# First projections of a recurrent block: strip pairs by seven half-size block products instead of eight

## The edit

In blocks 1 to 9 two strips of one kind are taken together as a pair, two pairs in a block. For the K tiles 0 to 7, the weights of a pair are a 2 x 2 arrangement (two strips by two groups of four K tiles: a11, a12, a21, a22) and the inputs another (two groups of K tiles by two token halves). Their product is formed with seven block products of 12 matmuls each in place of eight, in the manner of Winograd's form of Strassen's algorithm. K tiles 8 to 15 are multiplied as before. GpSimd forms four sums of weight blocks for every pair, and once four differences of inputs; ACT and DVE split each of them into high and low parts. The product that several outputs share is copied out of PSUM three times a pair by ACT (`keep`), and DVE adds the parts. Squares move from DVE to ACT, the loops over the blocks are unrolled, and PSUM banks are assigned anew. The room of the gated result now holds differences and sums, so that its tiles are written to DRAM block by block and read back in the last block.

The diff, cut to its core:

```diff
         WSX, _ = sb("WSX", [P, 2, 2, UT, P], F32R, offset=U_AT + 32 * TOK * 4)
         NRM, _ = sb("NRM", [P, TOK], offset=U_AT + 32 * TOK * 4)
+        XT, _ = sb("XT", [P, 3, 2, KQ, HALF], F32R, offset=Y_AT + 4 * TOK * 4)
+        SUMS, _ = sb("SUMS", [P, 4, KQ, P], offset=Y_AT + 16 * TOK * 4)
+        WSS, _ = sb("WSS", [P, 2, 2, KQ, P], F32R, offset=U_AT + 36 * TOK * 4)
+        SNAP, _ = sb("SNAP", [P, 4, HALF], offset=QS_AT)
+        XD0, _ = sb("XD0", [P, 2, KQ, HALF], offset=Y_AT + 16 * TOK * 4)
+        XD1, _ = sb("XD1", [P, 2, KQ, HALF], offset=T_AT + 8 * 572 * 4)
...
+        def pair(i, q):
+            return 8 * i + 4 * q, 2 * (i - 1) + q
+        def c_bank(q, j, h):
+            return (PS[:, 0] if j == 0 else (PS, Z)[q][:, 1])[:, h, 0:HALF]
+        A_BANK = Z[:, 0, 0, 0:HALF]
+        def gate_bank(n, first):
+            return Z[:, n % 2] if first else (PS[:, 1], PS[:, 0], PS[:, 1], Z[:, 1])[n]
+        def y_at(kt):
+            return (kt + 4) % KR
...
+            def load_block(i):
+                for q in range(2):
+                    m, p = pair(i, q)
+                    col = q * RNN + i * BLK
+                    for u in range(2):
+                        for s in range(2):
+                            if u:
+                                sp.wait_ge(w_sum, DIFFS + 4 * p + 4 - s)
+                            load_unit(m + 2 * u + s, s, w_in_a[:, u * UT:(u + 1) * UT, col + s * P:col + (s + 1) * P])
+                        if q == 0 and u == 0:
+                            load_gates(i, False)
...
+            pool.wait_ge(s_low, DIFFS)
+            for p in range(PAIRS):
+                m = 8 + 4 * p
+                if p:
+                    pool.wait_ge(s_low, DIFFS + 4 * p)
+                for slot in range(2):
+                    pool.wait_ge(unit_in[slot], 16 * (m // 2 + 1))
+                a11, a12, a21, a22 = (raw[:, r, k * KQ:(k + 1) * KQ] for r in range(2) for k in range(2))
+                pool.tensor_tensor(SUMS[:, 0], a21, a22, ALU.add).then_inc(w_sum, 1)
+                pool.wait_ge(w_sum, DIFFS + 4 * p + 1)
+                pool.tensor_tensor(SUMS[:, 1], SUMS[:, 0], a11, ALU.subtract).then_inc(w_sum, 1)
+                pool.tensor_tensor(SUMS[:, 2], a11, a21, ALU.subtract).then_inc(w_sum, 1)
+                pool.wait_ge(w_sum, DIFFS + 4 * p + 2)
+                pool.tensor_tensor(SUMS[:, 3], a12, SUMS[:, 1], ALU.subtract).then_inc(w_sum, 1)
             for n in range(4):
                 add_square(n, n % 2, 1, n == 0)
...
+            def product(z, w, x, first, last, done):
+                for c in range(KQ):
+                    w_hi, w_lo = w(c)
+                    x_hi_, x_lo_ = x(c)
+                    pe.matmul(z, w_hi, x_hi_, start=first and c == 0, stop=False, skip_group_check=True)
+                    pe.matmul(z, w_hi, x_lo_, start=False, stop=False, skip_group_check=True)
+                    ins = pe.matmul(z, w_lo, x_hi_, start=False, stop=last and c == KQ - 1, skip_group_check=True)
+                if done is not None:
+                    ins.then_inc(done, 1)
...
+            def straight(slot, q, j, tiles, new, last):
+                for c in tiles:
+                    for h in range(2):
+                        z, kt = c_bank(q, j, h), UT + c
+                        x_hi_, x_lo_ = U[:, kt, half(h)], U[:, KD + kt, half(h)]
+                        pe.matmul(z, WS[:, slot, 0, c, :], x_hi_, start=new and h == 1 and c == 0, stop=False, skip_group_check=True)
+                        pe.matmul(z, WS[:, slot, 0, c, :], x_lo_, start=False, stop=False, skip_group_check=True)
+                        ins = pe.matmul(z, WS[:, slot, 1, c, :], x_hi_, start=False, stop=last and c == UT - 1, skip_group_check=True)
+                return ins
+            def two_strips(i, q):
+                m, p = pair(i, q)
+                pe.wait_ge(w_low, m + 1)
+                if p:
+                    pe.wait_ge(snap, 3 * p)
+                else:
+                    pe.wait_ge(gates_out, 4)
+                product(A_BANK, w_of(0, 0), x_of(0, 0), True, False, p_done)
+                pe.wait_ge(strip_out, 4 * i + 2 * q - 1)
+                pe.wait_ge(gates_out, 4 * i - 2)
+                product(c_bank(q, 0, 0), w_of(0, KQ), x_of(KQ, 0), True, False, unit_done)
+                pe.wait_ge(s_low, DIFFS + 4 * p + 3)
+                if p == 0:
+                    pe.wait_ge(s_low, DIFFS)
+                if q == 0:
+                    pe.wait_ge(strip_out, 4 * i)
+                    pe.wait_ge(gates_out, 4 * i - 1)
+                else:
+                    pe.wait_ge(gates_out, 4 * i)
+                product(c_bank(q, 1, 1), w_of(1, 0), x_of(0, 1), True, False, p_done)
+                pe.wait_ge(w_low, m + 2)
+                product(c_bank(q, 1, 0), w_of(1, KQ), xt_of(2), True, False, unit_done)
+                pe.wait_ge(s_low, DIFFS + 4 * p + 1)
+                pe.wait_ge(snap, 3 * p + 1)
+                product(A_BANK, s_of(0), xt_of(0), False, False, s_done)
+                pe.wait_ge(w_low, m + 3)
+                straight(0, q, 0, range(KQ), True, False)
+                pe.wait_ge(s_low, DIFFS + 4 * p + 2)
+                pe.wait_ge(snap, 3 * p + 2)
+                product(A_BANK, s_of(1), xt_of(1), False, True, s_done)
+                straight(0, q, 0, range(KQ, UT), False, False).then_inc(unit_done, 1)
+                pe.wait_ge(s_low, DIFFS + 4 * p + 4)
+                product(c_bank(q, 0, 1), s_of(0), x_of(KQ, 1), False, True, s_done)
+                pe.wait_ge(w_low, m + 4)
+                pe.wait_ge(p5_out, p + 1)
+                straight(1, q, 1, range(UT), False, True).then_inc(unit_done, 1)
...
+                        if first:
+                            if n >= 2:
+                                pe.wait_ge(gates_out, n - 1)
+                        elif n == 2:
+                            pe.wait_ge(gates_out, 4 * i + 1)
+                        else:
+                            pe.wait_ge(strip_out, 4 * i + (2, 3, 0, 4)[n])
...
+            def chain_square(i):
+                for j in range(2):
+                    act.wait_ge(decay, i * 4 + 3 + j)
+                    nc.scalar.activation(T[:, 10 + j, 0:TOK], T[:, 4 + j, 0:TOK], ACT.Square).then_inc(a_square, 1)
...
+            def y_back(n):
+                act.dma_start(Y[:, 4 + 4 * n:8 + 4 * n, :], yT[4 * n:4 * n + 4].rearrange("t p n -> p t n")).then_inc(y_in, 16)
+            def y_store(i):
+                act.wait_ge(y_done, 2 * i + 2)
+                act.dma_start(yT[2 * i:2 * i + 2].rearrange("t p n -> p t n"), Y[:, 2 * i % 4:2 * i % 4 + 2, :]).then_inc(y_kept, 16)
...
+            def sums_ahead(p):
+                if p:
+                    act.wait_ge(s_done, 3 * p)
+                sum_high(p, 2, WSS[:, 0, 0])
+                sum_high(p, 3, WSS[:, 1, 0])
...
+            def two_strips(i, q, last):
+                m, p = pair(i, q)
+                act.wait_ge(unit_done, m)
+                sum_high(p, 1, WS[:, 1, 0, 0:KQ, :])
+                act.wait_ge(unit_in[1], 16 * (m // 2 + 1))
+                nc.scalar.activation(WS[:, 1, 0, KQ:UT, :], raw[:, 1, KQ:UT, :], ACT.Copy).then_inc(w_high, 1)
+                act.wait_ge(p_done, 2 * p + 1)
+                if p:
+                    act.wait_ge(strip_out, 4 * i + 2 * q - 1)
+                keep(p, 0)
+                high(m + 2, 0, (m + 2) // 2)
+                if q == 0:
+                    chain_decay(i - 1)
+                act.wait_ge(s_done, 3 * p + 1)
+                keep(p, 1)
+                sum_high(p, 4, WSS[:, 0, 0])
+                if last and q:
+                    act.wait_ge(y_kept, 16 * 8)
+                    y_back(0)
+                if q == 0:
+                    chain_square(i - 1)
+                high(m + 3, 1, (m + 3) // 2)
+                if last and q:
+                    y_back(2)
+                if q == 0:
+                    gate_high(i)
+                act.wait_ge(s_done, 3 * p + 2)
+                act.wait_ge(strip_out, 4 * i + 2 * q)
+                keep(p, 2)
+                if last and q:
+                    y_back(1)
+                    act.wait_ge(s_low, DIFFS + 4 * PAIRS)
+                    y_back(3)
+                if q == 0:
+                    chain_root(i - 1)
+                else:
+                    conv_high(i, 0)
+                    conv_high(i, 1)
+                high(m + 4, 0, (m + 4) // 2)
+                if not (last and q):
+                    sums_ahead(p + 1)
...
+            def block_a(i, last):
+                two_strips(i, 0, last)
+                two_strips(i, 1, last)
+                if last:
+                    for kt in range(4):
+                        y_split(kt)
+                sigmoid_gate(i, 0)
+                if last:
+                    for kt in range(4, 6):
+                        y_split(kt)
+                else:
+                    y_store(i - 1)
+                sigmoid_gate(i, 1)
```

(150 more changed lines are left out.)

222 lines of the change are left out of this document (142 added, 80 removed).

## The program it belongs to

```python
def rglru_mixer(u, conv_buf, h0, w_in, conv_w, conv_b, w_r, b_r, w_i, b_i, lam, w_out):
    proj = u @ w_in                                  # u: 544 tokens x 2048, w_in: 2048 x 5120
    xr, gate = proj[..., :D_RNN], proj[..., D_RNN:]  # D_RNN = 2560
    xpad = jnp.concatenate([conv_buf.astype(xr.dtype), xr], axis=1)
    xc = conv_b + xpad[:, 0:T] * conv_w[0]
    for k in range(1, CONV_W):
        xc = xc + xpad[:, k:k + T] * conv_w[k]
    xb = xc.reshape(B, T, N_LRU_BLOCKS, LRU_BLOCK)   # 10 blocks of 256 channels
    r = jax.nn.sigmoid(jnp.einsum('btnc,ncd->btnd', xb, w_r).reshape(B, T, D_RNN) + b_r)
    i = jax.nn.sigmoid(jnp.einsum('btnc,ncd->btnd', xb, w_i).reshape(B, T, D_RNN) + b_i)
    log_a = -LRU_C * r * jax.nn.softplus(-lam)
    a = jnp.exp(log_a)
    b = jnp.sqrt(-jnp.expm1(2.0 * log_a)) * (i * xc)
    # h_t = a_t * h_(t-1) + b_t over the tokens
    y = hs * jax.nn.silu(gate)
    return y @ w_out, new_buf, h_last
```

## Where the time went without the edit

| | before |
|---|---|
| time, median of 3 runs | 1789.38 us |
| lowest and highest of the runs | 1789.3 and 1791.63 us |
| profiled execution: span from first to last instruction | 1788.3 us |
| PE busy | 1735.5 us, 97% of the span |
| DVE busy | 1063.9 us, 59% |
| ACT busy | 883.0 us, 49% |
| POOL (GpSimd) busy | 235.9 us, 13% |
| mean granted TensorE clock | 0.994 |

### Profiler output for the unedited kernel

One profiled execution on the slowest core, in us unless ns is written; L12 is line 12 of the kernel. 1 busy time (PEld: TensorE's weight loads), 2 busy tenths in 40 slices (PEclk: granted clock), 3 DMA queues, 4 the chain that ended last, 5 costly groups with the idle time before them and its releaser, 6 DMA issues.

```text
span 1788.3 us, 35741 instructions
## 1 busy us (share of the span) xinstructions
PE 1735.5 (97%) x14123; PEld 1666.4 (93%) x14123; DVE 1063.9 (59%) x1781; ACT 883.0 (49%) x1385; POOL 235.9 (13%) x182
## 2 busy tenths in 40 slices
PE   7999999999999999999999999999999999999997
PEld 6999999999999999999899999999997888899995
DVE  5676555676557522468666576575765656722365
ACT  6444444334444412355576666666675555622344
POOL 2000000000000010103232222322321111001110
PEclk9999999999999999999999999999999999999998
DMA  9232232332322233664522222222225777522565
GB/s 275 89 97 81 82 92 84 94 87 77 88 88 71 77 97 88 180 182 129 187 84 60 78 66 69 75 60 84 61 71 154 216 233 216 163 83 82 153 170 185
DMA packets 311714, 205.97 MB, mean 115 GB/s; under 512 B 9040, under 2 KB 287712, under 8 KB 311520
## 3 DMA queue, kind: packets, MB, share of 16 engines
q1 hardware_dynamic: 308668, 194.86, 37.6%
q0 software_dynamic: 2864, 9.15, 1.4%
q10 hardware_dynamic: 68, 0.41, 0.1%
HBM read 188.42 MB, written 15.97 MB: 114 GB/s over the span
## 4 chain that ended last, share of the span: by engine, by line
PE 42%; DVE 5%; issue 2%; ACT 1%; DMA 0%; SPq 0%; ACTq 0%; DVEq 0%
PE PS L799 11%; PE PS L800 10%; PE PS L801 10%; PE Z L1133 2%; PE Z L1143 1%; DVE T L2195 1%; PE Z L1167 1%; PE Z L1039 1%; PE Z L1070 1%; DVE Y L2442 1%; PE Z L1036 1%; PE Z L1048 1%; PE Z L1037 1%; DVE WS L1861 1%; PE Z L1072 1%
## 5 line engine op out<-in xcount | busy, mean ns | idle before, releaser
L799 PE MATMUL PS<-U,WS 128*128 128x272 f32 x3680 | 1079.6, 293 | 15.9 <-DVE U L2148 2.9
L801 PE MATMUL PS<-U,WS 128*128 128x272 f32 x3680 | 1065.7, 290 | 0.0
L800 PE MATMUL PS<-U,WS 128*128 128x272 f32 x3680 | 1062.4, 289 | 0.0
L799 PEld LDWEIGHTS PS<-U,WS 128*128 128x128 f32 x3680 | 694.6, 189 | 27.0 <-issue 12.5
L800 PEld LDWEIGHTS PS<-U,WS 128*128 128x128 f32 x3680 | 694.7, 189 | 1.6
L801 PEld LDWEIGHTS PS<-U,WS 128*128 128x128 f32 x3680 | 694.0, 189 | 0.0
L1861 DVE TENSOR_TENSOR WS<-raw,WS 128x1024 fp32r<-128x1024 f32 (+1 forms) x202 | 252.2, 1249 | 313.5 <-ACT WS L1343 310.6
L1343 ACT ACTIVATE WS<-raw 128x1024 fp32r<-128x1024 f32 (+1 forms) x204 | 211.5, 1037 | 460.0 <-PE PS L801 459.9
L681 POOL TENSOR_TENSOR raw<-raw,GN 128x1024 f32<-128x1024 f32 x76 | 151.8, 1998 | 532.1 <-DMA raw<-in_b_w_in_dram 457.1
L703 POOL COPY T<-T 128x544 f32<-128x544 f32 x2 | 1.7, 864 | 610.9 <-ACT T L1488 561.2
L2207 DVE TENSOR_TENSOR T<-T,Z 128x256 f32<-128x256 f32 (+1 forms) x64 | 33.2, 518 | 61.8 <-PE Z L1049 61.1
(11 more groups left out here) (298 smaller groups left out, 2154.5 us busy)
## 6 DMA issues: line engine op xcount, KB each, us to landing
raw<-in_a_w_in_dram SPq DMA_DIRECT2D x80, 512.0 KB, 3.9
raw<-in_b_w_in_dram SPq DMA_DIRECT2D x64, 512.0 KB, 4.1
raw<-in_a_w_out_dram SPq DMA_DIRECT2D x32, 512.0 KB, 3.9
KPG<-in_cache_k_dram SPq DMA_DIRECT2D x64, 256.0 KB, 3.0
raw<-in_b_w_out_dram SPq DMA_DIRECT2D x32, 512.0 KB, 3.9
VPG<-in_cache_v_dram SPq DMA_DIRECT2D x60, 256.0 KB, 3.0
T<-scratch_x SPq DMA_DIRECT2D x64, 136.0 KB, 3.4
RAW<-in_a_w_out_dram SPq DMA_DIRECT2D x12, 512.0 KB, 4.1
```

What stands on the lines that cost most here:

```text
L799: pe.matmul(psum, w_hi, x_hi, start=first, stop=False)
L800: pe.matmul(psum, w_hi, x_lo, start=False, stop=False)
L801: return pe.matmul(psum, w_lo, x_hi, start=False, stop=last)
```

## A guess before measuring

The prediction took TensorE to bound the blocks: 1789 us, less 27 saved, plus 39 for stalls and 1 for differences and DRAM return, gave 1802 us. It predicted 1800 us, range 1766 to 1828 us.

## Timing with the edit

Slower: a run takes 4.5% more time than it did.

The changed kernel takes 1870.86 us (median of 4 runs, 1870.31 to 1872.99), the kernel before on the same chips 1790.35 us. The ratio is 1.0452, with a 95% interval from 1.0439 to 1.0464: slower by 4.5%, or 80.5 us.

A forecast was written before the change was run, and what follows sets the result against it.

The forecast's parts named there:

- The saving: TensorE in the blocks: 216 matmuls fewer at 0.126 us each, 27.2 us in all, 3.0 us a block.
- The wait in the second pair: TensorE wants the first sum's low part at 25.7 us, DVE has it at 28.5 us: 2.8 us stall a block.
- The wait at the gates: Second gate strip needs two additions and two multiplications before its sigmoid, and DVE reaches them late: estimated 1.5 us a block.
- From waits to a block's length: Each block: 4.3 us of stalls against 3.0 us saved, so it grows by about 1.3 us, nine blocks by 12 us.
- The differences and the way back from DRAM: GpSimd's input differences before the first pair and the gated result's return from DRAM may add 1 us.
- The sum: Whole kernel: 1789 - 27 + 39 + 1 = 1802 us, given as a prediction of 1800 us.

## Review

### Why the prediction was right in direction and wrong in size

**What sets the outcome.** While GpSimd runs a two-input operation, most of DVE's operations wait for it to end, and the other way round. In the blocks of the changed kernel PE waits for DVE's results, so these waits lengthen every block; in block 0 they hold up the first convolution. With GpSimd's weight sums and input differences cut to a few columns, and everything else kept, the kernel took 1790.5 us, against 1870.9 us with them and 1790.4 us before. GpSimd's work thus costs 80 us, the whole distance: 61.5 us by the sums of weights and 20.4 us by the differences of inputs, each taken away alone. Of the 61.5 us, 35.8 us came back with GpSimd additions that nobody reads, so these are shown to be DVE's and GpSimd's waiting for each other. That the rest is the same is read from DVE's busy time in a block (7.0 us more with the whole sums, for a block 6.9 us longer) and not shown by a run. The forecast had nothing for this: it priced the operations of GpSimd and DVE as if each engine ran alone.

The Trainium skill states the mechanism on its page "SBUF — State Buffer", section "SBUF: two separate sides": VectorE and GpSimd share one pair of ports, held for a whole instruction by whichever starts first, and VectorE asks for it with two SBUF inputs (beside a GpSimd operation that reads SBUF) or in a two-port mode. The trace agrees: a DVE operation on 32 columns took 2.5 us beside GpSimd's of 2.5 to 2.9 us, against 0.24 us alone, and an addition with one input in PSUM kept its 0.42 us.

**The saving: 27.2 us, right as work, but never received.** It was forecast as 216 matmuls of 0.126 us. The trace has exactly 216 fewer. But with GpSimd's work nearly gone, the kernel took as long as before: PE's busy time fell by 18.3 us only, at a granted clock of 0.989 in place of 0.994, and 17.6 us came back as idle time, 8.9 us in the second pairs and 8.8 us in the last block. What the seven products would give with those two waits mended was not measured.

**The wait in the second pair: right place and chain, too short.** The forecast was 2.8 us in each block, by a chain of the weights' landing, three of GpSimd's sums, their splits, DVE's two recurrences (the scan over the tokens, for two channel groups) and the low part of the first sum, which PE needs. Measured: 4.8 us in each of nine blocks. The chain was placed closely up to the landing: the split that lets the next transfer start ended at 12.2 us into the first pair (forecast 12.6) and the weights landed 4.0 us later (forecast 3.9). Then the step failed in which GpSimd's and DVE's operations were priced as if each engine ran alone. Three sums took 4.9 us, not 3.0, and DVE was ready for its recurrences at 23.5 us instead of 21.2 us. Some 0.8 us of the 1.9 us lies in the price itself: half of a 128x1024 operation's 1998 ns was taken for a sum of 128x512, and such a sum took 1.26 us with DVE idle, 3.8 us for three. The other 1.1 us is waiting for DVE. In that stretch DVE's splits and small copies show the waiting of the other side: 2.27 instead of 1.23 us for a split, 1.27 instead of 0.17 us for a copy of 24 columns.

**The wait at the gates: right in size.** This is PE's wait for a sigmoid that stands behind DVE's additions. Forecast 1.5 us a block, measured 10.3 us in eight, 1.3 us each. That the size came out is in part luck, since the wait takes up what PE gains elsewhere: with one recurrence moved it grew by 12.5 us in all.

**From waits to a block's length: wrong as a method.** The forecast took PE's work at full clock and added two waits, 55.7 us a block; it took 59.8 us. With the waits as measured (4.8 and 1.3 us) the same sum gives 57.5 us, and nearly all of the last 2.3 us is PE's matmuls at the lower clock (PE was busy for 53.6 us a block, where 408 matmuls of 0.126 us are 51.4). But PE no longer sets the length. When one recurrence was moved behind the awaited split, its wait fell from 4.8 to 1.7 us and the kernel stayed at 1872.9 us, since the gates waited longer instead. When PE's idle time was filled with 36 matmuls a block, the granted clock over the blocks rose from 0.96 to 0.98 and the kernel took 1874.3 us, no less than the changed kernel's 1870.9 us. When 12 GpSimd operations a pair that nobody reads were added to a version with almost no sums, the kernel went from 1809.4 to 1845.1 us, and a block by 4.1 us, about as much as DVE's busy time in it (3.7 us). In three versions with the same DVE instructions the block was DVE's busy time plus about 12 us (59.8 with 48.0, 57.0 with 44.7, 52.9 with 41.0); in the last of them PE was busy for 98% of the time as well. The forecast had DVE's load from the trace before, in which it waited 107 us of 400 for work, and didn't ask how near to full the change would bring it.

**The differences and the way back from DRAM: forecast 1 us, far too small.** The forecast gave these two terms no working. With the input differences cut to a few columns, the kernel took 1850.4 us, 20.4 us less: ten GpSimd operations of 2.5 to 2.9 us lay over DVE's first convolution, so that PE stood still for 16.6 us before the fourth strip of block 0, and the granted clock was 0.50 from 80 to 90 us. In the last block PE's longest wait at the gates was 8.6 us, where the other blocks had 1.3 us: ACT's splits waited for the gated result from DRAM, and DVE's and ACT's work for the gates stood in order behind them. No run took the store to DRAM away alone, so that this part, about 7 us, is read from the trace and not shown by a run.

**The sum.** Forecast: 54.4 to 55.7 us a block, 12 us for nine, and 1 us for the rest. Measured: 54.4 to 59.8 us a block, 49 us for nine; 20 us at the start; about 7 us in the last block. That is 76 of the 80.5 us. The direction was a narrow call: the forecast set 4.3 us of waits against 3.0 us saved in a block.

**The lower clock was a symptom.** PE's busy time after the change is 3.4 us longer with 27.2 us less work in it, so by this estimate the lower clock took some 30 us of PE's time. As the version with filler matmuls shows, in the blocks this was time that PE would otherwise have spent waiting.

### What to carry to other kernels

Work handed to GpSimd isn't free for VectorE: before moving it there, list the VectorE operations that will run beside it, and give each of them the duration of the GpSimd operation that may stand in its way (here 1.3 to 2.9 us for operations of 0.2 to 0.8 us). The Trainium skill warns of it too, on its page "Perfetto Trace Analysis", section "Optimizing Scalar/DVE Operations": moving operations from VectorE to GpSimd might not help, as they share a port. Here the sums and differences on GpSimd cost 80 us. When matmuls are traded for additions, splits and copies, first sum the busy time of the engine that gets them over one block, and ask whether that engine's chain will become the block's length; then a saved matmul may be worth nothing, as here, and so may a wait that is only moved.

### What was not expected of the hardware

- Short operations suffer most. A copy of 24 columns on VectorE took 1.27 us beside GpSimd, seven times its 0.17 us; and a GpSimd operation on 8 columns took 1.10 us instead of 0.20 us beside a VectorE split of 1.23 us. In the overlaps shown the two engines alternate, one instruction each, so that the number of instructions in an overlap counts as well as its length.
- One-input VectorE operations waited too (a multiply-add with constants on 32 columns: 2.51 us instead of 0.29 us), while a two-input one with one operand in PSUM did not (0.42 us).
- After 4.8 us without a matmul the granted clock was 0.50 for 4 us (19 matmuls where 32 fit at full clock), the lower of its two levels, 1.2 GHz. Keeping TensorE busy with matmuls that are thrown away brought the clock back, and no time (1874.3 against 1870.9 us).
